# Half chains of the output projection among the last attention tiles, and tanh in three FFN gates

## What was changed

A new unit q computes kc 0 to 7 (the attention half) of the rows m = 4 to 7 of the projection between the last attention tiles, in bank 7; VectorE copies each half chain to SBUF (part), and Q adds the four to the residual in SBUF (part_add). The chains of m = 4 to 7 then hold only kc 8 to 15. From the first q on the scores rotate over three banks in place of four. Loads of weights are listed earlier or behind other gates, and the fourth part of the residual's load waits for part_add. Three of the first gates take tanh on ScalarE, and VectorE makes x (1 + tanh(x/2)) of it; the factor 0.5 goes into the product with up.

```diff
@@ -59,6 +59,7 @@
 H4_TILE = [0, 1, 2, 3, 4, 0, 1, 2, 3, 4, 0, 1, 2, 5, 6, 7]
 H4_BEFORE = {5: 0, 6: 1, 7: 2, 8: 3, 9: 4, 10: 5, 11: 6, 12: 7}
 W_OUT_SECOND = [4, 5, 12, 13, 14, 15, 6, 7, 8, 9, 10, 11, 2, 3, 0, 1]
+TANH_GATES = [(0, 0, 0), (0, 1, 0), (1, 0, 0)]
 DN_PART = [6, 6, 5, 5]
 DN_FROM = [0, 6, 12, 17]
 DN_BLOCK = BLOCK_ORDER.index("dn0")
...
-    "SVfS2V3f2SVSHpf2SfVTf5HpSfSfVf4SfSfHpf4VSf4pf8pf5VSVSV4f3pf2S2V2f6pf3PH4R4VSVf5HpS2V2S4VSVSVSVSVSVSVSVSVSVSVSVSVSVSVSVSVSVSVSVS2VSVSVSVSVSVSVSVSVSVSVS"
...
+    "VfSVfS2V3f2SVSHpf2SfVTf5HpSfSfVf4SfSfHpf4VSf4pf8pf5VSVSV4f3pR2f2S2V2f6pf3PH4VSVf5HpS2V2S4qVSVSVSqVSVSqVSVSVSqVSVSqVSVSVSqVSVSVSqVSVSqVSVS2VSqVSVSqVSVS"
...
@@ -367,8 +368,8 @@
         for j4 in range(4):
             for w in range(2):
                 self.free[12 + 2 * j4 + w] = ("glu_a", (2 * j4 + 1) * 3 + 2)
-        self.free[20] = self.free[21] = ("conv", 15)
-        self.n_rows = self.n_step = self.n_post = self.n_side = 0
+        self.free[20], self.free[21] = ("conv", 11), ("conv", 15)
+        self.n_part = self.n_rows = self.n_step = self.n_post = self.n_side = 0
 
     def fill(self, n):
         for _ in range(n):
@@ -452,7 +453,7 @@
                         self.tile.append(dict(h=h, hb=hb, n=n, tc=tc, g=g, br=br, i=i, c0=c0, c1=c1, m=i - (nt - 4) if br == 2 else i - 4 - 4 * tc))
 
     def score_bank(self, *event):
-        items = (0, 1, 7, 6) if FOUR_FROM <= self.n_s < FOUR_TO else (0, 1)
+        items = (0, 1, 6) if self.n_part and self.n_s < FOUR_TO else (0, 1, 7, 6) if FOUR_FROM <= self.n_s < FOUR_TO else (0, 1)
         b = items[self.n_s % len(items)]
         self.n_s += 1
         return b, self.claim([b], *event)
@@ -513,7 +514,7 @@
                     self.add("rows", self.n_rows)
                     self.n_rows += 1
                 elif kind == "R":
-                    self.next_block(("xr03", 0) if n_xres else None)
+                    self.next_block((f"xr0{min(self.ring - 24, 3)}", 0) if n_xres else None)
                 elif kind == "X":
                     self.add("xres", n_xres)
                     n_xres += 1
@@ -525,9 +526,19 @@
                         self.wo_clr[m] = self.claim([m], "res", 0, m)
                     self.add("wo", 0, m, kc, m, self.wo_clr[m])
                     n_b += 1
+                elif kind == "q":
+                    m, kc = 4 + self.n_part // 8, self.n_part % 8
+                    if kc == 0:
+                        self.wo_clr[m] = self.claim([7], "res", 0, "part", m)
+                    self.add("wo", 0, m, kc, 7, self.wo_clr[m])
+                    if kc == 7:
+                        self.add("part", m, 7)
+                    self.n_part += 1
+                elif kind == "Q":
+                    self.add("part_add")
                 elif kind == "w":
-                    m, kc = (n_w // 8, 8 + n_w % 8) if n_w < 32 else (4 + (n_w - 32) // 16, n_w % 16)
-                    if kc == 0:
+                    m, kc = (n_w // 8, 8 + n_w % 8) if n_w < 64 else (8 + (n_w - 64) // 16, n_w % 16)
+                    if kc == 0 or (kc == 8 and 4 <= m < 8):
                         self.wo_clr[m] = self.claim([m % 4], "res", 0, m)
                     self.add("wo", 0, m, kc, m % 4, self.wo_clr[m])
                     self.wo_at = m
@@ -648,7 +659,10 @@
 
     def glu_list(self, part, jb, cc, tc, bank):
         done = "g_silu" if part == "gate" else "g_mul"
-        clr = self.claim([bank], done, jb, cc, tc)
+        if part == "gate" and (jb, cc, tc) in TANH_GATES:
+            clr = self.claim([bank], "glu_out", "gate", jb, cc, tc)
+        else:
+            clr = self.claim([bank], done, jb, cc, tc)
         for kc in range(16):
             yield self.add("gu", part, jb, cc, tc, kc, bank, clr)
         yield self.add(done, jb, cc, tc, bank)
@@ -830,12 +844,14 @@
         self.acc = [at(136256, [2, 512], F32), at(194176, [2, 512], F32)]
         self.cs = [[at(o, [512]) for o in p] for p in ((176768, 158784), (157760, 156736), (105536, 104512))]
         self.xr = [at(58432, [16, 512], F32), at(91200, [16, 512], F32)]
+        self.part = self.rtt + [self.xr[0][:, m, :] for m in (13, 14)]
         self.HB = [at(o, [16, 512]) for o in (123968, 159808, 140352)]
         self.qmnT, self.omT = at(176704, [4, 512]), [at(180800, [4, 512]), at(159808, [4, 512])]
         self.Pm = [at(156736 + 1024 * j, [512]) for j in range(3)]
         self.omem = [at(184896 + 1024 * j, [4, 128]) for j in range(2)]
         self.rdm = [at(186944 + 64 * j, [4], F32) for j in range(2)]
         self.wmq = at(199616, [16, 256])
+        self.thg = [at(203776 + 2048 * j, [512], F32) for j in range(2)]
         self.sqn = [at(o, [512]) for o in (187072, 188096, 189120, 190144, 195584)]
         self.teps = [at(193536 + 1024 * j, [512]) for j in range(2)]
         self.rn = [at(191488 + 2048 * j, [512], F32) for j in range(2)]
@@ -1060,7 +1076,9 @@
                 h, m, kc, b, clr = u
                 cb = m // 2
                 i = 22 + cb if h == 0 or cb > 1 else 34 - cb
-                if kc == 0:
+                begins = kc == 0 or (kc == 8 and h == 0 and 4 <= m < 8)
+                ends = kc == 15 or (kc == 7 and h == 0 and 4 <= m < 8)
+                if begins:
                     ring(i)
                     clear(clr)
                 if kc < 8:
@@ -1070,9 +1088,11 @@
                 else:
                     PE.wait_ge(S("silu"), h, kc - 8)
                     cat = self.catB
-                ins = nc.tensor.matmul(bank[b], lhsT=self.slot(i)[:, kc, m % 2 * 128:(m % 2 + 1) * 128], rhs=cat[:, kc % 8, h * 512:(h + 1) * 512], start=(kc == 0), stop=(kc == 15))
+                ins = nc.tensor.matmul(bank[b], lhsT=self.slot(i)[:, kc, m % 2 * 128:(m % 2 + 1) * 128], rhs=cat[:, kc % 8, h * 512:(h + 1) * 512], start=begins, stop=ends)
                 if kc == 15:
                     ins.then_inc(*S("wo").tick(h, m))
+                elif ends:
+                    ins.then_inc(*S("wo").tick("part", m))
             elif kind == "n_ssq":
                 k, i, ms, b, clr = u
                 if i == 0:
@@ -1375,10 +1395,15 @@
             elif kind == "g_silu":
                 jb, cc, tc, b = u
                 ACT.wait_ge(S("gate"), jb, cc, tc)
-                if silus > 1:
-                    ACT.wait_ge(S("g_mul"), *P.silus[silus - 2])
-                ACT.wait_ge(S("n_ssq"), 1, 3)
-                act(out=self.sqn[silus % 2], in_=bank[b], func=AF.Silu).then_inc(*S("g_silu").tick(jb, cc, tc))
+                if (jb, cc, tc) in TANH_GATES:
+                    if silus > 1:
+                        ACT.wait_ge(S("glu_out"), "gate", *P.silus[silus - 2])
+                    act(out=self.thg[silus % 2], in_=bank[b], func=AF.Tanh, scale=half).then_inc(*S("tanh").tick("gate", jb, cc, tc))
+                else:
+                    if silus > 1:
+                        ACT.wait_ge(S("g_mul"), *P.silus[silus - 2])
+                    ACT.wait_ge(S("n_ssq"), 1, 3)
+                    act(out=self.sqn[silus % 2], in_=bank[b], func=AF.Silu).then_inc(*S("g_silu").tick(jb, cc, tc))
                 silus += 1
             elif kind == "s4":
                 n, = u
@@ -1577,9 +1602,24 @@
                     h, tc = P.turn_at(t)
                     DVE.wait_ge(S("turn"), t)
                     v.tensor_copy(out=self.catA[:, h, tc * 512:(tc + 1) * 512], in_=bank16[b][:, 0:512]).then_inc(*S("turn_d").tick(t))
+            elif kind == "part":
+                m, b = u
+                DVE.wait_ge(S("wo"), "part", m)
+                if m == 4:
+                    DVE.wait_ge(S("acc1"), 7)
+                v.tensor_copy(out=self.part[m - 4], in_=bank[b]).then_inc(*S("res").tick(0, "part", m))
+            elif kind == "part_add":
+                DVE.wait_ge(S("xr01"), 0)
+                DVE.wait_ge(S("res"), 0, "part", 7)
+                for m in range(4, 8):
+                    dst = self.xr[0][:, m, :]
+                    ins = tt_(out=dst, in0=self.part[m - 4], in1=dst, op=ALU.add)
+                ins.then_inc(*S("res").tick(0, "parts"))
             elif kind == "res":
                 h, m, b = u
                 dst = self.xr[h][:, m, :]
+                if h == 0 and 4 <= m < 8:
+                    DVE.wait_ge(S("res"), 0, "parts")
                 DVE.wait_ge(S("wo"), h, m)
                 DVE.wait_ge(S(f"xr{h}{m // 4}"), 0)
                 tt_(out=dst, in0=bank[b], in1=dst, op=ALU.add).then_inc(*S("res").tick(h, m))
@@ -1621,14 +1661,28 @@
                 DVE.wait_ge(S("mo"), h, m)
                 DVE.wait_ge(S("res"), h, W_OUT_SECOND[15] if h else 15)
                 tt_(out=dst, in0=bank[b], in1=dst, op=ALU.add).then_inc(*S("res_m").tick(h, m))
+            elif kind == "g_silu":
+                jb, cc, tc, b = u
+                if (jb, cc, tc) in TANH_GATES:
+                    g = P.silus.index((jb, cc, tc))
+                    DVE.wait_ge(S("tanh"), "gate", jb, cc, tc)
+                    DVE.wait_ge(S("n_ssq"), 1, 3)
```

(24 more changed lines are left out.)

## The computation

```python
h = rms_norm(x, norm_mix)
q, kc, vc, ksl, vsl, kw, vw, g, u = split(h @ w_in)
o_nsa = g0 * compressed(q) + g1 * selected(q) + g2 * window(q)   # 8 heads of 128
o_conv = silu(layer_norm(conv31(glu(u))))                        # 1024 channels
x = x + concatenate([o_nsa, o_conv]) @ w_out                     # 2048 x 2048
x = x + memory_cross_attention(rms_norm(x), rms_norm(mem))       # 4 heads, 256 tokens
x = x + (silu(h @ w_gate) * (h @ w_up)) @ w_down                 # h = rms_norm(x), hidden 5632
```

## Baseline

| | |
|---|---|
| profiled execution: its time / its span | 1641.29 us / 1640.3 us |
| TensorE busy | 1577.1 us (96%) |
| VectorE busy | 935.6 us (57%) |
| ScalarE busy | 545.3 us (33%) |
| 580 to 600 us: TensorE, VectorE, ScalarE busy | 17.24, 16.70, 19.63 us |
| granted TensorE clock, every core | 0.996 |
| chain of waits: share of TensorE, VectorE, DMA, ScalarE | 88%, 4%, 3%, 3% |

### Profiler output for the unedited kernel

How to read it: one execution, slowest core, us unless ns; L and a number is a source line. 1 busy time by engine, 2 the same in 40 slices (tenths; PEclk the granted TensorE clock), 3 DMA queues, 4 the chain that set the end, 5 groups by cost and what they waited for, 6 DMA issues and landing times.

```text
span 1640.3 us, 28097 instructions; the slowest of 8 cores (1639.0 to 1640.3 us)
## 1 busy us (share of the span) xinstructions
PE 1577.1 (96%) x9666; PEld 817.3 (50%) x9666; DVE 935.6 (57%) x1928; ACT 545.3 (33%) x965; POOL 73.7 (4%) x144
## 2 busy tenths in 40 slices
PE   4899999999999999999899999999999999999998
PEld 2566554667666454444344444444444444444443
DVE  3545112456566775434566776776777678654444
ACT  2454134587878885343541111111111110000000
POOL 0000000000000000000000000000000000000000
PEclk9999999999999999999999999999999999999999
DMA  9984274541601699649227556555565555889884
GB/s 213 251 206 67 46 116 78 78 92 22 113 19 25 138 203 228 132 65 184 65 103 113 93 80 93 86 87 94 78 93 88 84 84 92 143 145 167 148 142 102
DMA packets 54504, 182.69 MB, mean 111 GB/s; under 512 B 7776, under 2 KB 23776, under 8 KB 40288
## 3 DMA queue, kind: packets, MB, share of 16 engines
q0 software_dynamic: 19056, 111.32, 45.0%
q1 hardware_dynamic: 35312, 69.58, 15.3%
HBM read 266.43 MB, written 16.91 MB: 173 GB/s over the span
## 4 chain that ended last, share of the span: by engine, by line
PE 88%; DVE 4%; DMA 3%; ACT 3%; issue 2%; SPq 0%; DVEq 0%; ACTq 0%; POOLq 0%
PE pair L1154 17%; PE bank L1154 13%; PE bank L1174 8%; PE pair L1174 8%; PE bank L975 6%; PE pair L916 6%; PE bank L916 6%; PE bank L1073 5%; PE pair L1043 4%; PE bank L1020 4%; PE bank L1138 2%; DMA arena<-xc 2%; PE pair L1098 2%; PE pair L1073 2%; PE bank L987 1%
## 5 line engine op out<-in xcount | busy, mean ns | idle before, releaser
L1154 PE MATMUL pair<-arena 128*128 128x512 bf16 x1280 | 289.3, 379 | 0.0
L1319 ACT ACTIVATE arena<-bank,arena 128x512 bf16<-128x512 f32 (+3 forms) x402 | 211.4, 585 | 50.8 <-PE bank L1022 24.8
L1154 PE MATMUL bank<-arena 128*128 128x512 bf16 x960 | 220.2, 379 | 0.0
L1154 PEld LDWEIGHTS pair<-arena 128*128 128x128 bf16 x1280 | 125.3, 98 | 151.0
L1680 DVE TENSOR_TENSOR arena<-arena 128x1024 bf16<-128x1024 bf16 (+2 forms) x216 | 127.8, 611 | 77.6 <-DMA arena<-wblk 38.6
L975 PE MATMUL bank<-arena 128*128 128x352 bf16 x768 | 155.3, 313 | 2.1 <-DVE arena L1520 2.1
L1154 PEld LDWEIGHTS bank<-arena 128*128 128x128 bf16 x960 | 93.9, 98 | 113.3
L1174 PE MATMUL bank<-arena 128*128 128x512 bf16 x616 | 138.2, 379 | 0.2 <-DVE arena L1665 0.2
L1174 PE MATMUL pair<-arena 128*128 128x512 bf16 x616 | 138.2, 379 | 0.0
L916 PE MATMUL bank<-arena 128*128 128x512 bf16 (+2 forms) x736 | 123.4, 322 | 1.5 <-DVE arena L1451 1.5
L1020 PE MATMUL bank<-arena 128*128 128x512 bf16 (+1 forms) x368 | 120.8, 337 | 1.9 <-ACT arena L1319 0.9
(11 more groups left out here) (205 smaller groups left out, 1714.1 us busy)
## 6 DMA issues: line engine op xcount, KB each, us to landing
arena<-wblk POOLq DMA_DIRECT2D x84, 1024.0 KB, 10.1
arena<-xc SPq DMA_DIRECT2D x16, 1024.0 KB, 14.7
arena<-wblk POOLq DMA_DIRECT2D x16, 768.0 KB, 9.0
arena<-wblk POOLq DMA_DIRECT2D x16, 640.0 KB, 8.6
arena<-arena SPq DMA_DIRECT2D x64, 135.0 KB, 5.8
arena<-xq SPq DMA_DIRECT2D x8, 1024.0 KB, 14.8
x<-arena SPq DMA_DIRECT2D x32, 256.0 KB, 4.2
arena<-x SPq DMA_DIRECT2D x32, 256.0 KB, 9.1
```

The source lines that it names most:

```text
L1154: ins = nc.tensor.matmul(bank[b], lhsT=lhs[:, q, :], rhs=rhs[:, q, :], start=(k in (0, 1, 3, 5) and q == 0), stop=(q == 7), skip_group_che ...
L1319: ins = act(out=self.Pt[z % NPTS][:, c:e], in_=bank[b][:, c:e], func=AF.Exp, bias=self.biasT[:, bc:bc + 1])
```

## On the chip

Change in run time: +0.76%.

The changed kernel takes 1655.97 us (median of four runs, 1655.69 to 1656.9) beside 1643.42 us for the kernel before. Times of kernels are medians of the executions in which both dies show the same clock; a few, in which one shows a lower clock than the other, are left out. The ratio is 1.0076, with a 95% interval from 1.0061 to 1.0091, so the change costs 10 to 15 us. The forecast was 1632.4 us.

The account below looks back on a forecast made before the run. ScalarE sets the pace in the last attention tiles; behind the memory stage TensorE bounds the span, so both gains reach the end: 1643.4 - 5.5 (half chains) - 5.5 (tanh) = 1632.4 us, range 1629.3 to 1638.0.

Parts of the forecast that it names:

- the first loads move forward as well: Projection weights: blocks 26 to 29 are wanted some 7 us earlier, but the first loads also move forward; no separate price.
- They nearly fit; I charge 1 us: Last attention tiles: 32 projection matmuls nearly fit TensorE's slack; 1 us charged for three score banks, four evictions and jitter.
- the forecast put 5.5: Half chains: gain about 5.5 us from taking 32 matmuls, 6.9 us, out of the stretch behind the attention tiles.
- The slack: Last attention tiles: ScalarE's exponentials set the pace, leaving TensorE roughly 2 us in each of four heads of 16 tiles.
- the price of the score bank: Last attention tiles: three score banks instead of four, charged within 1 us together with four VectorE evictions and jitter.
- the four evictions: Last attention tiles: four more evictions on VectorE, charged within 1 us together with the three score banks and jitter.
- Tanh: Memory stage: tanh shares the exponentials' table, so swaps of 1.28 us go; gain about 5.5 us after a deduction.
- TensorE's two waits behind such loads: Memory stage: TensorE stands 2.20 and 2.28 us at two places where silu swaps ScalarE's table.
- The third term: Memory stage: the norm's 16 products start 1.9 us earlier, two table loads less a silu that stays.
- strongest way to slower: Half chains stretch attention by 6.9 us, projection waits some 8 us for a late weight block; near 1647 us.
- The chance of 0.05 for slower: Whole kernel: chance of slower 0.05, beside 0.90 for faster and 0.05 for same.

## Review

### Why the prediction was wrong

**The main cause was two weight loads moved earlier, and the prediction counted that move as help.** It said that weight blocks are wanted earlier "but the first loads move forward as well", and gave the move no price. With only the four loads moved, and nothing else of the change, the kernel took 1653.23 us, 11.7 over the kernel before on the same chip, 1641.6 us (ratio 1.0072, 1.0055 to 1.0089); the whole change costs 12.5. Blocks 24 and 25 may be loaded when the last GLU matmul has freed their ring slots, and that same matmul frees the rows which 24 copies carry to the convolution. Listed late, the loads had started 46 us after the copies; listed early, they start with them. The copies then take a median of 9.1 us to land instead of 2.9, TensorE waits 10.25 us, and the clock is granted at its lower level for some microseconds after the idle time. The two transfers are issued by two different engines, and the loads still slow the copies. The Trainium skill says the same: transfers that the scalar, sync or gpsimd engine starts "will ultimately run on the same 16 DMA engines and interleave with each other" (DMA: Bandwidth & Descriptors, Issuing engines are not separate DMA queues); the trace agrees, with 9.1 us against 2.9.

**The fix for it moved the collision.** With the two loads held until the copies had landed, the kernel still took 1646.5 us there, 4.9 over the kernel before. They then ran beside the write of the selection (7.3 us to land, 1.5 before), and VectorE waited 4.07 us for the masks. Held so long, one block also came 1.10 us late for the first half chain.

**"They nearly fit; I charge 1 us": the half chains were not hidden.** TensorE was to run them in the time that ScalarE's exponentials leave it in the last attention tiles. (6.9 us less 1 is 5.9; the forecast put 5.5 without a reason for the rest.) The slack was read rightly as a sum, about 2 us a head for 1.7 us of matmuls. But the last two of the four heads went from 8.68 to 10.03 and 10.57 us, and on the profiled core the last tiles lost 5.8 us, against the 6.9 us taken out of the projection. The mis-sized term was the price of the score bank. With three banks in place of four and no half chain at all, a head took 9.73 us, 1.05 more, and the kernel 1642.01 us, 5.4 over the same kernel with four banks by their ratios. A sum of busy times doesn't see that. VectorE has a burst at each head's end (1.1 us of products, 2.1 us of queued mask products, then the copy that frees the turned head's bank). With four banks ScalarE ran 38 exponentials through these bursts without a gap; with three a score waited for that copy and ScalarE for the score. Above the 9.73 us, the head of 10.57 loses 0.6 to the single bank in which the half chains follow each other: with each chain's first matmul behind the eviction of the one before, it took 9.95. The 0.2 to 0.3 us that are left in these two heads go to the half chains' matmuls by this reckoning; the two heads before them were not taken apart. With the two loads held and the addition of the half chains moved back, the half chains still cost 3.1 us against tanh alone (1639.3 against 1636.2 us).

**The addition of the half chains was left out of the sum.** The prediction had the four evictions, but not where the addition stands: VectorE runs its units in the plan's order, and there it waited 2.43 us for the residual's load and worked 2.50 us in front of the casts that TensorE needed next. Moving it behind the second residual block, with three weight loads waiting for an earlier part of the residual, took 7.2 us off the kernel whose loads were held (1646.5 to 1639.3 us); without the wait, the projection's first 16 matmuls also ran in 3.62 us instead of 5.69.

**Tanh came near its forecast, but not by all of its terms.** The forecast was 5.5 us; alone it gave 5.3 by the medians (1636.2 against 1641.6 us, ratio 0.9972, 0.9962 to 0.9982, which is 3.0 to 6.2 us). Between 796 and 850 us there were seven table loads of 1.28 us before and three with tanh, and TensorE's two waits behind such loads, 2.20 and 2.28 us, fell to 0.8 and to none. The third term, 1.9 us for the norm, gave nothing: the norm's logarithm still needs a load behind tanh, and it now waits 1.05 us for TensorE's sum instead. In the traces the FFN run starts 3.7 us earlier, which is what the two waits gave back; that the time came so near 5.5 is in part luck. The Trainium skill prices a swap higher, about 2.66 us with a drain (ScalarE: Activation LUTs, What ACT_TABLE_LOAD costs). Here the load of 1.28 us is all that shows: the next activation starts 1.30 us after the load does (824.44 to 825.74).

**The other side was named, but with the wrong transfer.** The prediction's strongest way to slower, near 1647 us, was a weight block that comes too late for the projection, 8 us, beside tiles stretched by 6.9 us. The tiles did stretch about so, 5.8 us on the profiled core. But no wait of the projection for a block shows in the changed kernel: weights that came early held up another stage's transfer. The chance of 0.05 for slower was too small for a change that touches the order of three queues.

**In sum:** on the profiled cores 13.0 us for the row copies, 5.8 for the last tiles and 5.0 at the addition stand against 4.4 from the shorter projection and 3.8 from the memory stage, together 15.6 at the start of the long FFN run.

### What to carry to other kernels

Before a load is moved earlier, look at what else the event that releases it sets free: here two loads that started on one event with 24 small copies took the copies from 2.9 to 9.1 us, and TensorE needed the copies next. Before slack on an engine is filled, price the buffers that change hands for it; a bank taken from a ring of four cost 5.4 us here, for 6.9 us of work that it made room for. And work put on an engine that runs its list in order costs its wait as well as its length to all that is queued behind it.

### What the runs showed of the hardware

The cost of a wait of TensorE went beyond the wait. After 10.25 us of idleness the granted clock was 0.50 from 551 to 557 us, four convolution matmuls took 0.62 us instead of 0.40, and the clock of that stretch of 20 us was 0.66; after waits of 3.15, 0.72 and 0.72 us at the addition, 16 matmuls took 6.13 us instead of 3.62. Without these waits (the loads held, the addition moved) the clock of 640 to 660 us was 1.00 again.
